# Weighted sum of the last attention: 512 query columns at a time instead of two halves of 256

### What is the reference?

```python
def _attend(q_nope, q_pe, k_nope, k_pe, v):
    s = (jnp.einsum('bqhd,bkhd->bhqk', q_nope, k_nope)
         + jnp.einsum('bqhr,bkr->bhqk', q_pe, k_pe))
    p = jax.nn.softmax(s * MLA_SCALE, axis=-1)
    return jnp.einsum('bhqk,bkhd->bqhd', p, v)
...
kv = (_rmsnorm(kv_a, kva_norm) @ w_kvb).reshape(B, L, MLA_HEADS, MLA_NOPE_DIM + MLA_V_DIM)
...
return (o.reshape(B, L, D_INNER) * jax.nn.silu(z)) @ w_out
```

### What does the change do?

The loop over two halves of the query columns becomes a loop over two halves of the key chunks. Each product now has 512 query columns and fills the whole of bank 6. The first nine products (chunks 0 to 2) wait until `ml_pl` has reached seven of the head's eight counts, the second nine (chunks 3 to 5) until it has reached eight. Before, the first 18 products of 256 columns waited for four counts and the second 18 for eight.

```diff
                     for half in range(2):
-                        pe.wait_ge(sem("ml_pl"), (h * 4 + 2 * half + 2) * 2)
-                        u = slice(half * CTX, (half + 1) * CTX)
-                        for c in range(NT):
-                            mm = three(ps[:, 6, u], rounded(M["kvTh"][:, c, :]), rounded(M["kvT"][:, c, :]),
-                                       rounded(M["pT"][:, c, u]), ML["pT"][:, c, u], c == 0, c == NT - 1)
+                        pe.wait_ge(sem("ml_pl"), h * 8 + 7 + half)
+                        for c in range(3 * half, 3 * half + 3):
+                            mm = three(ps[:, 6, :], rounded(M["kvTh"][:, c, :]), rounded(M["kvT"][:, c, :]),
+                                       rounded(M["pT"][:, c, :]), ML["pT"][:, c, :], c == 0, c == NT - 1)
                     mm.then_inc(sem("ml_oc_done"), 1)
```

### What did one profiled run look like?

How to read it: one execution, slowest core, us unless ns; L and a number is a source line. 1 busy time by engine, 2 the same in 40 slices (tenths; PEclk the granted TensorE clock), 3 DMA queues, 4 the chain that set the end, 5 groups by cost and what they waited for, 6 DMA issues and landing times.

```text
span 3411.3 us, 53848 instructions
## 1 busy us (share of the span) xinstructions
PE 3243.5 (95%) x21096; PEld 2857.6 (84%) x21096; DVE 2049.7 (60%) x3136; ACT 1263.4 (37%) x2102; POOL 1107.2 (32%) x881
## 2 busy tenths in 40 slices
PE   6998989999998989999999999999999998899998
PEld 5776879999986667777799999999999698788876
DVE  4445564445346664024758787887878764566667
ACT  3444253332224551011244334343443232455542
POOL 3331565557644135768700000000000162121235
PEclk8999999999999999999999999999999997999999
DMA  6222244434211124545321111111110321111122
GB/s 266 87 87 111 81 171 156 160 126 185 81 56 38 32 85 159 190 153 173 104 76 49 53 49 53 49 49 44 47 46 28 118 62 62 38 49 43 43 69 80
DMA packets 86058, 307.62 MB, mean 90 GB/s; under 512 B 8544, under 2 KB 10592, under 8 KB 84448
## 3 DMA queue, kind: packets, MB, share of 16 engines
q1 hardware_dynamic: 79120, 286.89, 24.6%
q10 hardware_dynamic: 6736, 17.83, 1.3%
HBM read 281.61 MB, written 23.07 MB: 89 GB/s over the span
## 4 chain that ended last, share of the span: by engine, by line
PE 73%; DVE 15%; DVEq 5%; ACT 3%; issue 2%; POOL 1%; DMA 1%; POOLq 0%; SPq 0%; ACTq 0%
PE ps L820 23%; PE ps L959 13%; PE ps L1115 9%; PE ps L1699 4%; PE ps L1737 2%; DVE arena L3156 2%; DVEq L3147 2%; DVE arena L3146 2%; DVE rstd L3162 2%; PE ps L935 2%; DVE arena L3152 1%; DVE arena L3143 1%; PE ps L1348 1%; PE ps L1799 1%; PE ps L1619 1%
## 5 line engine op out<-in xcount | busy, mean ns | idle before, releaser
L670 POOL TENSOR_TENSOR ringB_r<-ringA,consts 128x1024 fp32r<-128x1024 f32 (+1 forms) x210 | 306.4, 1471 | 1529.3 <-DVE arena L3231 1024.5
L820 PE MATMUL ps<-x_r,ringA_r 128*128 128x384 f32 (+1 forms) x1912 | 558.2, 357 | 11.5 <-DVE a_r L2601 5.0
L820 PE MATMUL ps<-x_r,ringB_r 128*128 128x384 f32 (+1 forms) x1912 | 544.7, 350 | 10.7 <-DVE a_r L2601 8.7
L673 POOL TENSOR_TENSOR ringA_r<-ringA,ringB_r 128x1024 fp32r<-128x1024 f32 (+1 forms) x210 | 383.7, 1840 | 20.8 <-issue 0.4
L820 PEld LDWEIGHTS ps<-x_r,ringB_r 128*128 128x128 f32 x1912 | 350.9, 189 | 34.5 <-issue 15.7
L820 PE MATMUL ps<-a_r,ringA_r 128*128 128x384 f32 x1472 | 375.9, 336 | 0.0
L820 PEld LDWEIGHTS ps<-x_r,ringA_r 128*128 128x128 f32 x1912 | 339.8, 189 | 38.6 <-issue 8.2
L959 PE MATMUL ps<-a_r,ringB_r 128*128 128x384 f32 (+1 forms) x1376 | 338.8, 355 | 11.6 <-DVE a_r L2713 9.3
L959 PEld LDWEIGHTS ps<-a_r,ringB_r 128*128 128x128 f32 x1376 | 249.2, 190 | 33.0 <-DVE a_r L2713 15.3
L2713 DVE TENSOR_TENSOR a_r<-arena,a_r 128x768 fp32r<-128x768 f32 (+1 forms) x120 | 179.9, 1537 | 160.5 <-ACT a_r L2144 160.0
L820 PEld LDWEIGHTS ps<-a_r,ringA_r 128*128 128x128 f32 x1472 | 267.3, 189 | 0.0
(11 more groups left out here) (429 smaller groups left out, 6756.4 us busy)
## 6 DMA issues: line engine op xcount, KB each, us to landing
ringA<-streamA SPq DMA_DIRECT2D x232, 512.0 KB, 3.6
arena<-streamC SPq DMA_DIRECT2D x140, 512.0 KB, 6.7
ringB<-streamB SPq DMA_DIRECT2D x100, 512.0 KB, 3.6
x_scratch<-x ACTq DMA_DIRECT2D x8, 1024.0 KB, 6.5
x<-x_in SPq DMA_DIRECT2D x2, 3072.0 KB, 11.7
hid_scratch<-arena SPq DMA_DIRECT2D x16, 384.0 KB, 4.5
arena<-hid_scratch SPq DMA_DIRECT2D x4, 1536.0 KB, 6.5
x<-x_scratch SPq DMA_DIRECT2D x3, 2048.0 KB, 11.0
```

Source lines behind the costliest of these rows:

```text
L670: nc.gpsimd.tensor_tensor(high_r[:, high_slot, t], ring[:, slot, t], ones[:, 0:1].broadcast_to([P, n]), ALU.mult)
L673: last = nc.gpsimd.tensor_tensor(ring_r[:, slot, t], ring[:, slot, t], high_r[:, high_slot, t].bitcast(F32), ALU.subtract)
L820: mm = nc.tensor.matmul(ps[:, bank + half, 0:tn], wk, src[:, k, t], start=k == 0 and i == 0, stop=k == DC - 1 and i == 2)
```

### How fast was the old version?

| what | value |
|---|---|
| median of 3 runs | 3418.72 us (3413.75 to 3421.57) |
| span of the profiled execution (the trace holds no other time of it) | 3411.3 us |
| TensorE products busy, whole span | 3243.5 us (95%) |
| TensorE weight loads busy | 2857.6 us (84%) |
| VectorE / ScalarE / GpSimd busy | 60% / 37% / 32% |
| mean granted clock of TensorE | 0.977 |
| from 3000 to 3200 us (middle of the last attention): TensorE products | 99.7% |
| the same stretch: weight loads / VectorE / ScalarE / GpSimd | 84% / 63% / 55% / 20% |
| the same stretch: granted clock | 1.00 |

### What happened to the run time?

The kernel needs nearly the same time, 0.20% more.

The changed kernel took 3421.75 us (median of 9 runs, 3419.74 to 3425.90), the kernel before 3413.80 us (median of 9 runs taken with it, 3407.52 to 3421.57). The ratio is 1.0020 with a 95% interval of 1.0012 to 1.0029: slower by 4 to 10 us. The median of before was 3418.72 us over the first three runs and sank with the later six.

A forecast was written before the change was run, and what follows sets the result against it. It took TensorE, 99.7% busy, to bound the last attention. A net loss of 0.4 to 0.55 us in each of 15 heads (6 to 8 us) plus 1.3 us in the last gave about 8 us slower: 3427 us, range 3421 to 3432.

The forecast's parts named there:

- The stall: Start of each head's weighted sum: waiting for seven of eight low parts, plus an unhidden weight load, loses about 0.6 us.
- The width: Weighted sum's products: 18 of 512 columns instead of 36 of 256 halve already hidden weight loads, saving about 0.05 us a head.
- What comes back: Next gate product: TensorE, coming later, need not wait there for GpSimd's split of the gate weights; up to 0.17 us.
- strongest way to the other side: Gate weights bind each head, hiding the later sum; only the last head pays, halved loads return 1 us: 3419 us; no own chance.
- The last head: Last head's sum: begins at 3297.78 before, but the seventh low part is ready near 3299.05, so 1.3 us more.

### Why the direction of the prediction was right and its size too large

The prediction said: wide products save next to nothing, the sum must wait for VectorE's seventh low part, about 8 us are lost. Its direction and cause held; the term that gives time back was too small.

**The cause.** The changed kernel is slower because its first product of the weighted sum waits for seven of a head's eight low parts instead of four. The sum began 0.54 us later in each head (2.01 us behind the last gate group instead of 1.47). With the later waits put alone into the kernel before, products still of 256 columns, a head took 24.23 us against 23.85 and the kernel 1.0027 times as long. With wide products kept and those that read low parts put last, a head took 23.83 to 23.85 us and the kernel 0.9998 times as long. By the traces, from the attention's start to the second half of its output product, the change cost 5.75 us, the later waits alone 7.42 us, and the wide products without the wait nothing (453.09 us against 453.11). Wait without width costs all of it, width without wait costs nothing.

**The stall, estimated at 0.6 us.** It measured 0.54. Adding VectorE's pitch to the start of its six operations gave the right moment. The unhidden weight load, also part of that estimate, shows behind the first product and not ahead of it.

**The width, estimated at 0.05 us saved per head.** Sum and scores took 6.33 us instead of 6.42 where wide products ran without the wait (and in another order), so 0.09 us. Beside the wait they took 6.46 us: the second wide product came 0.33 us behind the first instead of 0.23, and that 0.10 us eats the saving.

**What comes back, taken as up to 0.17 us: this is the step that failed.** The prediction took TensorE as what bounds the head, because it was 99.7% busy, and so saw little for the late sum to win back at the gate. The value product and the gate products behind it went from 4.07 us to 3.75, so 0.32 us came back. The prediction saw that GpSimd's split ended just ahead of the gate product, but counted little more than the 0.14 us between these two rows. The row of the product with the value weights covered the rest: its 1.13 us reach to 3071.35 us, while the next weight load came at 3071.42, and with an earlier split it comes 0.67 us sooner behind the value product. With GpSimd's split alone let start earlier in the kernel before, a head fell from 23.85 to 23.50 us and the kernel to 0.9982 of its time (0.9973 to 0.9991). So the gate weights, and not TensorE's own work, set the head's 23.85 us.

By the timeline the path to them is a ring over several engines: latent queries on TensorE, ScalarE's copy, VectorE's low parts and rope, ScalarE's rounding, VectorE's low part of the positional queries, GpSimd's split, next gate. Only its link to GpSimd was tested by a run; the rest is read from the rows. The sum does not lie on that ring. Of its 0.54 us, 0.32 went into time that TensorE had lost at the gate anyway; with 0.04 us more for sum and scores and 0.02 us in the other groups the head became 0.28 us longer. The two waits show as three periods: 23.50 us with neither, 23.85 with the wait for the gate weights alone, 24.13 with the late sum alone or with both.

The prediction had named this as its strongest way to the other side: gate weights that bind each head so tightly that the later sum hides behind them and only the last head pays. The gate weights did bind each head, but by 0.35 us, and the later sum was longer than that.

The Trainium skill's page "Perfetto Trace Analysis", in the section "Identifying the Most-Contended Engine", says that the busy share of matmuls is not a good measure of how close a kernel is to its limit, and names the share of weight loads, beside the share of peak arithmetic. The trace agrees: products of the kernel before were 99.68% busy from 3000 to 3100 us although each head held a wait of 0.35 us, weight loads 84%. The Trainium skill's same page, in the section "Tensor Engine Instruction (MATMUL, LD_WEIGHTS)", calls a matmul's time in the trace "a model, not a measurement"; here products of 256 columns are listed with 0.28 us and start 0.118 us apart. With the split made earlier in the kernel before, these two shares in the same stretch read so (us, products, weight loads, VectorE, ScalarE, GpSimd):

```profile
3000.00:3100.00 100.00, 100.00 (x648) 85.74 (x646) 61.38 (x131) 54.92 (x107) 26.24 (x40) 1.00 0.15 46
```

The products' share rose by 0.3 points where the head became 1.5% shorter; the weight loads' share rose by 1.7 points.

**The last head, taken as 1.3 us.** This held. Its sum started 1.39 us later: 4.32 us behind the first of its last eighteen transposes, against 2.93. The delay passed through all 144 products of the first half of the output product, and the second half began 53.42 us behind those transposes instead of 52.10, 1.32 us later. Behind that row the changed kernel's trace made up 1.10 us, in work that is the same in both kernels. No effect of the change can be read from that: the same stretch took 60.00 to 61.33 us in six traces, and 60.86 us in the changed kernel with only GpSimd's gate split made earlier. What makes it scatter was not looked for.

**The sum and the time.** Up to the second half of the output product the change costs 5.75 us by the traces: 3.85 us in fourteen heads, 0.66 us in the step ahead of the last head's transposes, 1.32 us behind them, less 0.09 us ahead of the second head. To the end of the span it is 4.65 us, with the scatter of the last stretch in it. The prediction's sum with 0.32 us in place of 0.17 is 0.6 - 0.05 - 0.32 = 0.23 us a head, 4.8 us with the last head, against the 5.75 us measured: this term accounts for the miss. That the medians differ by 7.95 us, almost the 8 us of the forecast, is in part luck: the interval of 4 to 10 us holds 5.75 as well as 8, and the changed kernel with GpSimd's split made earlier, which left the head at 24.13 us, was 1.0013 times the kernel before (1.0003 to 1.0023). The 3427 us were also built on a median of before of 3418.72 us, which later runs brought to 3413.80. Why single executions begin this attention up to 8 us apart stays open; the mean granted clock ahead of it, 0.98 in both kernels' traces, does not tell them apart.

### What carries over to other kernels?

A stall put into an engine's stream costs its length less the slack that the stream already had, so ask of the next wait behind it whether it was a wait before. A weight load that comes just behind another engine's release is a sign of one, even where the products look 99.7% busy. The sign does not give the size: in the changed kernel the load still came 0.05 to 0.13 us behind the release, and an earlier release won nothing. What sizes it is the distance from the product ahead to the second product behind the load, here 1.53 us with the wait and 1.20 us without. When two waits lie in one loop, work out the period that each gives alone and take the longer, here 24.13 us out of 23.85 and 24.13; do not add their costs. And wider products raise the wait to that of their last operand: order the products so that those with late operands come last, which here took the whole loss away.

### What did the runs show of the hardware?

fp32r products of 256 columns were sent 0.118 us apart although each weight load is listed with 0.19 us, so halving the number of loads at equal columns was worth 0.09 us of 4.2 us a head (measured with the products in another order). The first product behind a wait, whose weight load starts together with it, delays the next one: the first wide product after the wait was followed 0.33 us later by the next (3068.09 to 3068.42), against 0.23 us in the stream, and with narrow products behind the same wait it was 0.22 us against 0.12. Both times it is 0.10 us.
